# A mixed head for an encoder block, a fourth raw weight buffer, and keys copied by transfers

### Which function is being tuned?

```python
def reference(x, ...):
    h = rms_norm(x, norm_g)
    proj = h @ w_in                     # 1024 -> 4352 columns
    q, k, v, z_a, u_b, z_b, g_a, g_b = split(proj)
    attn = windowed_gqa(q, k, v, sink) * silu(z_a)      # |t-s| <= 128, 8 heads, 2 kv heads
    y_a = attn @ w_branch_a
    pool = multiscale_pool(u_b, pool_w, pool_scale) * silu(z_b)
    y_b = pool @ w_branch_b
    merged = sigmoid(g_a) * y_a + sigmoid(g_b) * y_b
    return rms_norm(x + merged @ w_out, final_norm_g)
```

### What was edited?

The key and value weights of the head are loaded and split in quarters and the first query tile in halves; its chunks are multiplied between those of keys and values. The warm-up products are three of 512 columns instead of two of 512 and two of 128. There are four raw buffers; loads from tile 4 on wait until all early pieces are split. The reduction of the squares now follows five chunks of query tile 1 instead of one, and the turning of rstd two chunks of query tile 2. ScalarE and VectorE split the next weights of the gate stage ahead of the other work on a tile. ScalarE and VectorE write the keys in one half; GpSimd issues four transfers that copy them to the other. ScalarE scales the distances before the sum of squares. Four small constant transfers become one, issued later, and the final gain has its own.

```diff
-RAWS = 3
+RAWS = 4
...
-EARLY = 2
-CONSTANTS_AT = INDEX[("q", 3)]
-HALF = D // 2
+EARLY = 3
+EARLY_PIECES = (("k", 0), ("v", 0), ("q", 0), ("k", 1), ("v", 1), ("k", 2), ("v", 2), ("q", 1), ("k", 3), ("v", 3))
+EARLY_TILE = {"k": 0, "v": 1, "q": 2}
+EARLY_CHUNKS = {"k": 2, "v": 2, "q": 4}
+CONSTANTS_AT = INDEX[("za", 0)]
+FINAL_GAIN_AT = INDEX[("ga", 4)]
...
         def split_count(w):
 
-            return EARLY + w + 1
+            return len(EARLY_PIECES) + max(w - EARLY + 1, 0)
...
-            for half in range(2):
-                for w in range(EARLY):
-                    load_early(w, half)
-                    load_input(EARLY * half + w)
-            for k in range(2 * EARLY, KD):
-                load_input(k)
-            load_weight(2)
...
+            def load_final_gain():
+                sp.wait_ge(pooled_l, NG)
+                sp.dma_start(g_final[:, :], final_g.to_broadcast([P, D])).then_inc(final_in, 16)
+
+
+            load_early(("k", 0))
+            load_input(0)
+            load_early(("v", 0))
+            load_input(1)
+            load_early(("q", 0))
+            load_early(("k", 1))
+            load_early(("v", 1))
+            load_input(2)
+            load_input(3)
+            load_early(("k", 2))
+            load_early(("v", 2))
+            load_input(4)
+            load_early(("q", 1))
+            load_input(5)
+            load_early(("k", 3))
+            load_early(("v", 3))
+            load_input(6)
+            load_input(7)
+            for w in range(EARLY, NW):
                 if w == CONSTANTS_AT:
                     load_constants()
+                if w == FINAL_GAIN_AT:
+                    load_final_gain()
...
+            def duplicate_keys():
+
+                pool.wait_ge(k_hi_done, 1)
+                pool.wait_ge(k_lo_done, 1)
+                for part in (k_hi, k_lo):
+                    for kv in range(2):
+                        rows, to = slice(kv * HD, (kv + 1) * HD), slice((1 - kv) * HD, (2 - kv) * HD)
+                        pool.dma_start(part[kv][to, :], part[kv][rows, :]).then_inc(keys_both, 16)
+
+            duplicate_keys()
...
+            act.wait_ge(made, 5)
+            nc.scalar.activation(dist, dist, ACT.Abs).then_inc(dist_abs, 1)
             act.wait_ge(gain_in, 16)
             input_hi(0)
 
             act.wait_ge(split_hi, 1)
-            split_early(1, 0)
+            split_early(("v", 0))
             input_hi(1)
-            split_early(0, 1)
+            input_square(0)
+            split_early(("q", 0))
+            split_early(("k", 1))
+            input_square(1)
+            split_early(("v", 1))
             input_hi(2)
-            split_early(1, 1)
-            for k in range(3, KD):
-                input_hi(k)
-                input_square(k - 3)
-            split(2)
-            for k in range(KD - 3, KD):
-                input_square(k)
-            act.wait_ge(made, 5)
-            nc.scalar.activation(dist, dist, ACT.Abs).then_inc(dist_abs, 1)
+            input_hi(3)
+            input_square(2)
+            split_early(("k", 2))
+            split_early(("v", 2))
+            input_hi(4)
+            input_square(3)
+            split_early(("q", 1))
+            input_hi(5)
+            input_square(4)
+            split_early(("k", 3))
+            split_early(("v", 3))
+            input_hi(6)
+            input_square(5)
+            input_hi(7)
+            input_square(6)
+            input_square(7)
+            split(INDEX[("k", 0)] + AHEAD)
+            scale_distances()
...
-                    for to in (slice(0, HD), slice(HD, P)):
-                        ins = nc.scalar.activation(k_hi[kv][to, :], k_t[rows, :], ACT.Copy)
+                    ins = nc.scalar.activation(k_hi[kv][rows, :], k_t[rows, :], ACT.Copy)
                 ins.then_inc(k_hi_done, 1)
...
-            def key_lo_both():
-
-                act.wait_ge(k_lo_done, 1)
-                for kv in range(2):
-                    rows, to = slice(kv * HD, (kv + 1) * HD), slice((1 - kv) * HD, (2 - kv) * HD)
-                    ins = nc.scalar.activation(k_lo[kv][to, :], k_lo[kv][rows, :].bitcast(F32), ACT.Copy)
-                ins.then_inc(k_lo_both, 1)
...
-            def finish(tiles):
+            def finish(tiles, splits_first=False):
+                if splits_first:
+                    for t in tiles:
+                        split(INDEX[t] + AHEAD)
...
-            finish(STEPS[-1])
+            finish(STEPS[-1], True)
             attention_hi(NB - 1)
-            finish(GATE_TILES[:2])
+            finish(GATE_TILES[:2], True)
             for t in GATE_TILES[2:]:
-                finish([t])
+                finish([t], True)
             for i in range(len(OUT_TILES) - AHEAD):
...
-            dve.wait_ge(early_in[0][0], 16)
-            nc.vector.tensor_copy(early(0, 0)[1], early(0, 0)[0]).then_inc(split_hi, 1)
+            dve.wait_ge(early_in[("k", 0)], 16)
+            nc.vector.tensor_copy(early(("k", 0))[1], early(("k", 0))[0]).then_inc(split_hi, 1)
             dve.wait_ge(gain_in, 16)
             input_lo(0)
-            split_early(0, 0)
-            split_early(1, 0)
+            split_early(("k", 0))
+            split_early(("v", 0))
             input_lo(1)
-            split_early(0, 1)
+            split_early(("q", 0))
+            split_early(("k", 1))
+            split_early(("v", 1))
             input_lo(2)
-            split_early(1, 1)
-            for k in range(3, KD):
-                input_lo(k)
-            split(2)
+            input_lo(3)
+            split_early(("k", 2))
+            split_early(("v", 2))
+            input_lo(4)
+            split_early(("q", 1))
+            input_lo(5)
+            split_early(("k", 3))
+            split_early(("v", 3))
+            input_lo(6)
+            input_lo(7)
+            split(INDEX[("k", 0)] + AHEAD)
...
-            def keys_and_values():
+            def head():
...
-                for k in range(KD):
-                    half, first = k * P // HALF, k * P % HALF == 0
+
+                def keys_and_values(k):
                     pe.wait_ge(h_hi_done, k + 1)
                     for t in tiles:
-                        if first:
-                            pe.wait_ge(split_hi, EARLY * half + INDEX[t] + 1)
+                        pe.wait_ge(split_hi, early_split(t[0], k))
                         own_and_halo(t, k, w_hi, h_hi, k == 0, False)
                     pe.wait_ge(h_lo_done, k + 1)
                     for t in tiles:
                         own_and_halo(t, k, w_hi, h_lo, False, False)
                     for t in tiles:
-                        if first:
-                            pe.wait_ge(split_lo, EARLY * half + INDEX[t] + 1)
+                        pe.wait_ge(split_lo, early_split(t[0], k))
                         ins = own_and_halo(t, k, w_lo, h_hi, False, k == KD - 1)
                         if k == KD - 1:
                             ins.then_inc(tile_done, 1)
+
+                def first_queries(k):
+                    pe.wait_ge(split_lo, early_split("q", k))
+                    dense(("q", 0), range(k, k + 1))
+
+                keys_and_values(0)
+                keys_and_values(1)
+                first_queries(0)
+                first_queries(1)
+                keys_and_values(2)
+                for k in range(3, KD):
+                    keys_and_values(k)
+                    first_queries(k - 1)
+                first_queries(KD - 1)
...
-                    pe.wait_ge(k_lo_both, 1)
+                    pe.wait_ge(keys_both, 16 * 4)
...
-            for n in (T, T, P, P):
+            for n in (T, T, T):
                 ins = nc.tensor.matmul(bank[4][:, 0:n], ident[:, :], scratch[:, 0, 0:n], start=True, stop=True)
             ins.then_inc(warmed, 1)
-            keys_and_values()
-            dense(("q", 0))
-            dense(("q", 1), range(0, 1))
+            head()
+            dense(("q", 1), range(0, 5))
             reduce_squares()
-            dense(("q", 1), range(1, 5))
+            dense(("q", 1), range(5, KD))
+            dense(("q", 2), range(0, 2))
             turn_rstd()
-            dense(("q", 1), range(5, KD))
-            dense(("q", 2))
+            dense(("q", 2), range(2, KD))
```

More of the change, by code:

```diff
@@ L50 @@
 UNITS = 2 * NB
+NCONST = 2 + NH + NG + NG * 2 * EDGE
 HEAD_TILES = [("k", 0), ("v", 0)] + [("q", j) for j in range(4)] + [("za", j) for j in range(4)]
@@ L85, in cols_of, with build @@
     return P if kind == "mix" else D
-def build(nc, x, x_t, w_in_t, w_ab_t, w_out_t, pool_w, attn_sink, pool_scale, norm_g_t, final_g,
-          edge_mask, edge_counts, out):
+def build(nc, x, x_t, w_in_t, w_ab_t, w_out_t, pool_w, norm_g_t, final_g, consts, out):
     with ExitStack() as ctx:
@@ L114, in build @@
         g_col = sb("g_col", [P, KD])
-        g_final = sb("g_final", [P, D])
         ident = sb("ident", [P, P])
@@ L119, in build @@
         minus_half = sb("minus_half", [P, NT])
```

(123 more changed lines are left out.)

### Where does the old version spend its time?

The page is one execution under the profiler, slowest core; times in us unless marked ns, Lnnn a source line. Parts: engine busy times, 40 slices in busy tenths (PEclk is TensorE's granted clock), DMA queues, the critical chain, the costliest instruction groups (busy, mean ns, idle before and its releaser), DMA issues.

```text
span 344.0 us, 4196 instructions; the slowest of 8 cores (341.7 to 344.0 us)
## 1 busy us (share of the span) xinstructions
PE 333.1 (97%) x1596; PEld 276.0 (80%) x1596; DVE 208.1 (60%) x341; ACT 162.5 (47%) x290; POOL 53.0 (15%) x49
## 2 busy tenths in 40 slices
PE   5999999999999999999999999999999999999993
PEld 2888888889898998988788888888888888888882
DVE  2796476766788989987645535353535353712445
ACT  2892397346778878776533131313232232412222
POOL 1071101000206347164600000000000000000010
PEclk9699999999999999999999999999999999999999
DMA  7973113123000221102384351323232232340023
GB/s 172 347 220 122 61 65 119 64 78 115 8 28 35 64 70 63 69 17 83 119 234 164 120 183 61 125 67 117 73 111 95 90 114 77 115 123 0 23 101 122
DMA packets 12213, 34.67 MB, mean 101 GB/s; under 512 B 2336, under 2 KB 2848, under 8 KB 12192
## 3 DMA queue, kind: packets, MB, share of 16 engines
q1 hardware_dynamic: 11904, 34.12, 31.1%
q10 hardware_dynamic: 288, 0.27, 0.2%
HBM read 32.29 MB, written 2.10 MB: 100 GB/s over the span
## 4 chain that ended last, share of the span: by engine, by line
PE 92%; issue 2%; DMA 2%; ACT 1%; DVE 1%; SPq 0%; POOLq 0%; POOL 0%; ACTq 0%
PE bank L1061 25%; PE bank L1062 25%; PE bank L1063 25%; PE bank L1094 4%; PE bank L1170 3%; DMA raw<-in_w_in 2%; PE bank L1096 2%; PE bank L1155 2%; PE bank L1157 2%; PE bank L1183 2%; PE bank L1182 2%; DVE w_lo L723 0%; ACT w_hi L487 0%; ACT u L710 0%; DVE arena_f L955 0%
## 5 line engine op out<-in xcount | busy, mean ns | idle before, releaser
L1061 PE MATMUL bank<-h_hi,w_hi 128*128 128x512 f32 (+1 forms) x288 | 107.8, 374 | 0.4 <-DVE w_lo L723 0.4
L1063 PE MATMUL bank<-h_hi,w_lo 128*128 128x512 f32 (+1 forms) x288 | 106.8, 371 | 0.0
L1062 PE MATMUL bank<-h_lo,w_hi 128*128 128x512 f32 (+1 forms) x288 | 106.7, 370 | 0.0
L723 DVE TENSOR_TENSOR w_lo<-raw,w_hi 128x1024 fp32r<-128x1024 f32 (+1 forms) x52 | 61.7, 1194 | 47.5 <-ACT w_hi L487 47.5
L1061 PEld LDWEIGHTS bank<-h_hi,w_hi 128*128 128x128 f32 x288 | 54.2, 188 | 10.2 <-DVE w_lo L723 0.8
L1063 PEld LDWEIGHTS bank<-h_hi,w_lo 128*128 128x128 f32 x288 | 54.2, 188 | 10.0
L1062 PEld LDWEIGHTS bank<-h_lo,w_hi 128*128 128x128 f32 x288 | 54.2, 188 | 9.5
L487 ACT ACTIVATE w_hi<-raw 128x1024 fp32r<-128x1024 f32 (+1 forms) x52 | 51.0, 990 | 14.8 <-PE bank L1063 14.7
L590 ACT ACTIVATE arena_f<-arena_f 128x512 f32<-128x512 f32 x16 | 10.1, 634 | 45.8 <-DVE arena_f L824 45.8
L824 DVE TENSOR_TENSOR arena_f<-bank,rstd_row 128x512 f32<-128x512 f32 x26 | 17.8, 685 | 17.9 <-PE bank L1063 17.9
L474 POOL TENSOR_TENSOR y_rstd<-y_ms,minus_half 128x1 f32<-128x1 f32 x4 | 2.2, 551 | 165.7 <-DVE y_ms L960 165.7
(11 more groups left out here) (144 smaller groups left out, 512.2 us busy)
## 6 DMA issues: line engine op xcount, KB each, us to landing
raw<-in_w_in SPq DMA_DIRECT2D x32, 512.0 KB, 3.7
raw<-in_w_ab SPq DMA_DIRECT2D x8, 512.0 KB, 3.6
raw<-in_w_out SPq DMA_DIRECT2D x8, 512.0 KB, 3.3
arena_f<-in_x_t SPq DMA_DIRECT2D x8, 384.0 KB, 8.2
arena_f<-in_x SPq DMA_DIRECT2D x4, 512.0 KB, 5.6
out<-arena_f SPq DMA_DIRECT2D x6, 256.0 KB, 2.1
raw<-in_w_in SPq DMA_DIRECT2D x4, 256.0 KB, 7.2
g_final<-in_final_g SPq DMA_DIRECT2D x1, 512.0 KB, 8.8
```

The lines of the kernel that those rows point to most:

```text
L723: nc.vector.tensor_tensor(w_lo[:, w % SPLITS, 0:n], raw[:, w % RAWS, 0:n], w_hi[:, w % SPLITS, 0:n].bitcast(F32), ALU.subtract).then_inc(s ...
L1061: nc.tensor.matmul(dst, a[0], b[0], start=start, stop=False)
L1062: nc.tensor.matmul(dst, a[0], b[1], start=False, stop=False)
L1063: return nc.tensor.matmul(dst, a[1], b[0], start=False, stop=stop)
```

### What were the times without the change?

| what | value |
|---|---|
| time of the profiled execution | 345.79 us |
| span of its slowest core | 344.0 us |
| TensorE busy | 333.1 us, 97% |
| VectorE, ScalarE, GpSimd busy | 60%, 47%, 15% |
| granted TensorE clock, slices 1 to 4 of 40 | 0.9, 0.6, 0.9, 0.9 of full speed |
| mean DMA rate | 101 GB/s |
| chain that ended last | TensorE 92%, transfers 2%, idle issue 2% |

### What was predicted before the run?

TensorE was taken to bound the kernel: 345.8 us profiled, minus 4 us regained in the head, plus 1.2 us waiting for query tile 2, gives 343.0 us, in 8 of 10 cases between 339.8 and 347.0 us.

### Did it help?

The kernel now needs 1.1% more time.

The kernel became slower by about 1%: ratio 1.0107 to the kernel before, 95% interval 1.0082 to 1.0133. Its undisturbed runs took 347.95 to 349.33 us, those of the kernel before in the same session 344.15 to 345.79 us.

A forecast was written before the change was run, and what follows sets the result against it.

The forecast's parts named there:

- What bounds it: Whole kernel: TensorE, which outside the head waits 0.4 us for data, so only its losses in the head move the end.
- I take 4 us back: Head: of roughly 5 us lost by TensorE, 4 us are regained; ScalarE and VectorE, nearly full there, keep some.
- 3 us lost to half clock: Head, from TensorE's first products to 15 us: about 6 us at 1.2 GHz instead of 2.4, so 3 us lost.
- TensorE should wait 3.3 - 2.1 = 1.2 us: Before query tile 2: its weights are split 3.3 us after the mean squares; three chunks cover 2.1 us, 1.2 us lost.
- I count them as zero: Gate splits first, fourth raw buffer, keys copied by transfers: they relieve engines TensorE does not wait for, so 0 us.
- Slower by low halves of h that come late, 349 us: Head, slower side: more pieces and earlier GpSimd sums slow VectorE; TensorE gaps, half speed until 25 us, longer tile 2 wait.

### Why was the prediction wrong?

The forecast was 343.0 us, slightly faster; the kernel takes about 348.6 us, 1.07% more than before.

**The main cause** is the place of the reduction of squares in TensorE's order. It moved from behind the first chunk of query tile 1 to behind the fifth, while VectorE still splits the weights of query tile 2 only at the end of the chain that the reduction starts. TensorE then waits 2.1 us ahead of query tile 2 and 0.6 us ahead of tile 3. With VectorE's split put ahead of that chain and nothing else changed, the ratio fell from 1.0107 to 1.0024; with the new order alone in the old kernel it rose to 1.0116, where two later waits of 0.7 and 0.9 us, which the changed kernel does not have, are part of the loss. With the reduction and what follows it put back in TensorE's order, and all else of the change kept, two runs took 346.07 and 346.46 us. Both directions are shown.

**What bounds it: TensorE, right.** The change acted through its waits, and through the clock that fell behind one of them; 60 us in the middle hold 260 products against 259.

**"I take 4 us back" in the head: wrong, the step that failed most.** The forecast counted 3 us lost to half clock and the waits ahead of the first products, roughly 5 us, and took most of it as gain; no row stood behind the share. The reduction came 0.8 us earlier for the same work (35.7 us against 33.6 + 2.8), and 0.4 to 0.5 us where the old and the mixed head were compared on eight cores with the same order behind them. Half rate did go, as forecast. Three things were misread.

First, the loss was read on core 5, the slowest. In the same profile, by the time that products take, TensorE ran at half rate for 6 to 7 us on cores 0, 5 and 6, for 3 to 4 us on cores 2 and 3, and not at all on cores 1, 4 and 7, which waited for data instead. The first three began the reduction at 34.2, 34.8 and 34.2 us, the next two at 32.8 and 33.1 us, the last three at 33.5, 34.2 and 34.0 us. A core without any half rate was thus 0.6 to 1.3 us ahead of core 5, not 3.

Second, full clock only made TensorE catch up with its suppliers: between 14 and 15 us core 0 has it busy for 0.51 us.

Third, the squares come earlier on ScalarE, so GpSimd's sums, which ran from 16 to 23 us in the kernel before, now run from 11 to 19 us, beside the splits that TensorE needs. A piece of 256 columns took VectorE 1.95 us beside them, 0.43 us alone; with these sums cut to 8 columns the reduction came 1.7 us earlier. The trace fits an engine that is held until the other's instruction ends: GpSimd's add ran from 11.37 to 13.23 us and VectorE's piece from 11.55 to 13.50 us. The Trainium skill, "SBUF — State Buffer", section "Who interferes with whom", says that a VectorE instruction with two SBUF inputs contends with a GpSimd instruction that reads SBUF, and calls the port pair that they share an exclusive lock. By that rule, the trace agrees.

**"TensorE should wait 3.3 - 2.1 = 1.2 us" for query tile 2: right in kind, mis-sized, and counted once too few.** The forecast took the time from the mean squares to the end of VectorE's split of tile 2, 3.3 us, less the three chunks that TensorE has left, 2.1 us. It waited 2.07 us. The 3.3 us were read from a kernel in which nothing ran beside the widening. Afterwards the distances are scaled earlier, so GpSimd's bias operation starts at 38.07 us, just ahead of the copy at 38.12 by which VectorE widens rstd, and the copy takes 1.41 us instead of 0.56. With the two bias operations moved away it took 0.56 us and the wait was 1.22 us, the forecast figure. The sum stopped there; the later rstd also delays the split of query tile 3, 0.56 us more of wait, and around each of the two waits about 0.27 us more goes, as products start further apart there. And on three of the six cores read, the clock fell after the wait: core 6 was granted 0.55 and 0.59 from 42 to 46 us, and these cores took about 1 us more up to the values.

**"I count them as zero", of the gate order, the buffer and the keys: nearly right.** Splits first cost TensorE 0.35 us at the first tile of the gate stage (0.76 us instead of 0.41); with the old order in addition to the moved split the ratio was 1.0007 against 1.0024. No wait of TensorE names the transfers of the keys: GpSimd issues them from 50.15 us, they land in 3 to 5 us, and the first scores start at about 76 us. They take 3.4 us off ScalarE (3.42 us of high parts became 1.70, and 1.70 us of low parts are gone), which TensorE did not wait for in the kernel before. The fourth raw buffer and the copies of the keys were not tried alone; with the split moved and the gate order put back both were still in the kernel, and its ratio of 1.0007 (0.9994 to 1.0020) is what they and the rest of the change cost, less what the head gains.

**The sum.** Minus 0.8 in the head, plus 3.2 behind it, plus 0.35 in the gate stage gives 2.8 us, and about 3.7 on cores whose clock fell. The spans of the six cores are 2.9 us longer on the mean; the time, which goes by the slowest core, grew by 3.7 us. The forecast had minus 4 plus 1.2.

**"Slower by low halves of h that come late, 349 us": the time is close, the mechanism the lesser part.** This way to the slower side was given little weight, and 348.6 us is near its figure. GpSimd's earlier sums do slow VectorE, and the waits for low halves of h are there, 0.5 to 1.6 us a core. But TensorE did not stay at half speed until 25 us, the head still gained on the whole, and the wait for tile 2 grew by another operation of GpSimd, the bias. So the closeness of the number is in part luck.

### What carries over to other kernels?

When work of the bottleneck engine is moved ahead of the start of a chain on other engines, look up what those engines do only at the chain's end, and whether the bottleneck now reaches it first; independent work queued behind the chain should be moved into the idle time ahead of it. Read a stage's loss on every core before pricing it, as clock and supply can trade places from core to core while the end stays, and check the clock against the time that one product takes. A duration read beside an idle GpSimd does not hold once GpSimd's work has moved next to it.

### What did the runs show that was not expected?

- Waits of about 2 us were enough for the clock to fall on some cores and not on others, three of the six read. After TensorE's wait ahead of query tile 2, kernel after, core 6 (the column behind GpSimd's is the clock):

```profile
40.00:42.00 2.00, 1.04 (x5) 0.87 (x6) 0.90 (x1) 0.00 (x0) 1.80 (x1) 1.00 0.17 18
42.00:44.00 2.00, 2.00 (x10) 1.76 (x9) 0.00 (x0) 0.00 (x0) 0.00 (x0) 0.55 0.66 244
44.00:46.00 2.00, 2.00 (x7) 1.57 (x7) 0.87 (x2) 1.81 (x3) 0.00 (x0) 0.59 0.00 0
46.00:48.00 2.00, 2.00 (x11) 1.60 (x10) 2.00 (x5) 1.78 (x3) 0.00 (x0) 1.00 0.01 4
```

  With the wait at 1.2 us (bias operations moved) or none (split ahead), all eight cores took the same time there, within 0.1 us. A shorter wait is no safeguard, though: with the reduction put back behind one chunk, core 3 waited 0.84 us for the sum of squares and its products took 0.63 us instead of 0.39 from 36.6 to 39.6 us.
- A copy that spreads six values of each partition over 768 columns, with one SBUF input, was held by a GpSimd operation as well: 1.41 us beside it, 0.56 us alone. The delay also went the other way: GpSimd's second bias operation, recorded from 39.22 us, took 2.34 us beside VectorE's split of 1.21 us, and 1.12 us in the kernel before, where VectorE was idle.
- The column of the granted clock can miss half rate. It reads 1.00 for core 0 of the kernel before throughout the head, yet TensorE, busy all the time, has 8 products in 2 us there and 13 in a later 2 us. One of 512 columns took 0.63 us, as on core 5 at a granted 0.50, and 0.39 us later:

```profile
11.00:13.00 2.00, 2.00 (x8) 1.71 (x8) 1.91 (x3) 1.66 (x3) 0.00 (x0) 1.00 1.03 360
15.00:17.00 2.00, 2.00 (x13) 1.74 (x13) 1.12 (x2) 2.00 (x4) 0.82 (x1) 1.00 0.98 306
```

- Half rate in the head did not decide who was late: before the change core 2, with 0.57 of full clock from 8 to 12 us, reached the reduction first, at 32.8 us, ahead of the three cores that never ran at half rate (33.5 to 34.2 us); core 5, at half clock from 9 to 15 us, came last, at 34.8 us.
